# Forgetting attention: two row blocks at a time, values in passes of 256 columns

### What does this kernel compute?

```python
x, w_in, ...            # x (1, 512, 1024) float32
h = rmsnorm(x); z = h @ w_in + b_in            # split: mLSTM q, k, v, o, i, f; attention fq, fk, fv, ff; gates gm, gf
y_m = (mLSTM branch, 4 heads of 128)
# the part that the change touches: 8 heads of 64, Q_BLOCK = 128
cum = jnp.cumsum(log_f, axis=-1)
for blk in range(s // Q_BLOCK):
    lo, hi = blk * Q_BLOCK, (blk + 1) * Q_BLOCK
    logits = (q[:, :, lo:hi] @ k[:, :, :hi].T) * scale + (cum[:, :, lo:hi, None] - cum[:, :, None, :hi])
    p = softmax(where(causal mask, logits, -inf))
    out[lo:hi] = p @ v[:, :, :hi]
# then
mix = sigmoid(gm) * (y_m @ w_br_mlstm) + sigmoid(gf) * (y_f @ w_br_fox)
x = x + mix @ w_out
x = x + swiglu(rmsnorm(x), w_gate, w_up, w_down)     # D_FF = 2816
out = rmsnorm(x)
```

### Which lines change?

Two row blocks of one head pair make a group, eight groups in all. In each, TensorE makes both transpositions, then the logits of both steps of the next group, then the four mask products, then the fill, then the values of the group. In the values, a key block that both row blocks see is taken once for 256 columns; the last key block is taken for 128. pT now holds both row blocks and lies where q_m and k_m were, so the first copies no longer wait for `y_m`. Banks 2 to 6 and 1 form three pairs that logits and transpositions share in turn. The places of the fill, of the splits and of the tanh are set anew. Waits on the values' semaphore count groups.

```diff
@@ -178,12 +178,12 @@
         W = G + 8 * K
         work = [at(f"work{i}", [P, SEQ], F32, W + 2 * K * i) for i in range(6)]
         square_out = at("square_out", [P, D], F32, W + 8 * K)
-        pT = at("pT", [P, 2, SEQ], F32, W)
         R = W + 12 * K
         q_m = at("q_m", [P, H_M, SEQ], F32, R)
         k_m = at("k_m", [P, H_M, SEQ], F32, R + 8 * K)
         q_f = at("q_f", [P, KB, SEQ], F32, R + 16 * K)
         k_f = at("k_f", [P, KB, SEQ], F32, R + 24 * K)
+        pT = at("pT", [P, 2, ROWS, 2 * P], F32, R)
         o_gate = at("o_gate", [P, KB, SEQ], F32, R + 32 * K)
         ymT_hi = at("ymT_hi", [P, KB, SEQ], F32R, R + 40 * K)
         ymT_lo = at("ymT_lo", [P, KB, SEQ], F32R, R + 48 * K)
@@ -322,12 +322,13 @@
 
         def half_keys(tile, q, low):
 
-            blocks = tile[:, :, 0:(q + 1) * P].rearrange("p h (j t) -> p h j t", t=P)
-            return blocks[:, :, :, low * HALF_ARRAY:(low + 1) * HALF_ARRAY]
+            t = (q % 2) * P + low * HALF_ARRAY
+            return tile[:, :, 0:q + 1, t:t + HALF_ARRAY]
 
         def half_rows(bank, q):
 
             return bank[:, 0:2 * (q + 1) * HALF_ARRAY].rearrange("p (h j t) -> p h j t", h=2, t=HALF_ARRAY)
+
 
         def normed(hT, bank, i, r, half):
...
@@ -625,7 +626,7 @@
                     mo_tanh_of(h)
 
             def take_yfT_hi(hp):
-                act.wait_ge(fox_pv, ROWS * (hp + 1))
+                act.wait_ge(fox_pv, 2 * (hp + 1))
                 act.activation(yfT_hi[:, hp, :], psum[FOX_Y][:, :], ACT.Copy).then_inc(yfT_hi_ready, 1)
 
             def fox_softmax(v):
@@ -644,9 +645,9 @@
 
                 _, q = fox_pair(v)
                 act.wait_ge(fox_T, 2 * v + 2)
-                if v >= 1:
-                    act.wait_ge(fox_pv, v)
-                act.activation(half_keys(pT, q, 1), half_rows(psum[3], q), ACT.Copy).then_inc(fox_PT[1], 1)
+                if v >= 2:
+                    act.wait_ge(fox_pv, v // 2)
+                act.activation(half_keys(pT, q, 1), half_rows(psum[fox_T_bank(v, 1)], q), ACT.Copy).then_inc(fox_PT[1], 1)
 
             def gate_tanh_of(c, n, bank):
                 col = (V_GM, V_GF)[n // 2] + 2 * c + n % 2
@@ -666,19 +667,20 @@
             mo_tanh_of(3)
             fox_softmax(1)
             take_ymT_hi(2)
-            act.wait_ge(y_m, H_M)
-            for v in range(FOX_PAIRS):
-                if v >= ROWS and v % ROWS == 0:
-                    take_yfT_hi(v // ROWS - 1)
-                if v in TANH_AT:
-                    first_gate_tanh(TANH_AT.index(v))
-                fox_take_low(v)
-                if v == 0:
+            for g in range(FOX_GROUPS):
+                if g >= 2 and g % 2 == 0:
+                    take_yfT_hi(g // 2 - 1)
+                fox_take_low(2 * g)
+                fox_take_low(2 * g + 1)
+                if g in TANH_AT:
+                    first_gate_tanh(TANH_AT.index(g))
+                if g == 0:
                     take_ymT_hi(3)
-                if v in SPLIT_AT:
-                    split_hi(G_BR + AHEAD + SPLIT_AT.index(v))
-                if v + 2 < FOX_PAIRS:
-                    fox_softmax(v + 2)
+                if g + 1 < FOX_GROUPS:
+                    fox_softmax(2 * g + 2)
+                    fox_softmax(2 * g + 3)
+                if g in SPLIT_AT:
+                    split_hi(G_BR + AHEAD + SPLIT_AT.index(g))
             take_yfT_hi(KB - 1)
             for n in range(len(TANH_AT), 4):
                 first_gate_tanh(n)
@@ -1063,11 +1065,9 @@
             def fox_take_high(v):
                 _, q = fox_pair(v)
                 dve.wait_ge(fox_T, 2 * v + 1)
-                if v == 0:
-                    dve.wait_ge(y_m, H_M)
-                if v >= 1:
-                    dve.wait_ge(fox_pv, v)
-                dve.tensor_copy(half_keys(pT, q, 0), half_rows(psum[2], q)).then_inc(fox_PT[0], 1)
+                if v >= 2:
+                    dve.wait_ge(fox_pv, v // 2)
+                dve.tensor_copy(half_keys(pT, q, 0), half_rows(psum[fox_T_bank(v, 0)], q)).then_inc(fox_PT[0], 1)
 
             for h in range(H_M):
                 mask_stabiliser(h)
@@ -1096,22 +1096,26 @@
             fox_divide(1)
             take_ymT_lo(2)
             split_lo(G_MO + 3 + AHEAD)
-            for v in range(FOX_PAIRS):
-                if v == 0:
+            for g in range(FOX_GROUPS):
+                fox_take_high(2 * g)
+                if g == 0:
                     open_gate(3)
-                fox_take_high(v)
-                if v == 0:
+                fox_take_high(2 * g + 1)
+                if g + 1 < FOX_GROUPS:
+                    fox_row_max(2 * g + 2)
+                    fox_row_max(2 * g + 3)
+                if g >= 2 and g % 2 == 0:
+                    take_yfT_lo(g // 2 - 1)
+                if g == 0:
                     ymT_product(3)
-                if v >= ROWS and v % ROWS == 0:
-                    take_yfT_lo(v // ROWS - 1)
-                if 1 <= v < FOX_PAIRS - 1:
-                    fox_divide(v + 1)
-                if v + 2 < FOX_PAIRS:
-                    fox_row_max(v + 2)
-                if v == 0:
+                if g + 1 < FOX_GROUPS:
+                    fox_divide(2 * g + 2)
+                if g == 0:
                     take_ymT_lo(3)
-                if v in SPLIT_AT:
-                    split_lo(G_BR + AHEAD + SPLIT_AT.index(v))
+                if g + 1 < FOX_GROUPS:
+                    fox_divide(2 * g + 3)
+                if g in SPLIT_AT:
+                    split_lo(G_BR + AHEAD + SPLIT_AT.index(g))
             take_yfT_lo(KB - 1)
 
...
@@ -1463,14 +1467,17 @@
                     lane = H_M + 2 * hp + h2
                     pe.matmul(banks[h2][:, 0:n], pick[head, lane:lane + 1].to_broadcast([DH_F, P]), rows_both[head, cols],
                               start=False, stop=False)
+
+            def fox_mask(v):
+                _, q = fox_pair(v)
                 for h2 in range(2):
-                    pe.matmul(banks[h2][:, q * P:n], ident_b[:, :], mask_b[:, :], start=False,
+                    pe.matmul(psum[logit_bank(2 * v + h2)][:, q * P:(q + 1) * P], ident_b[:, :], mask_b[:, :], start=False,
                               stop=True).then_inc(logits, 1)
 
             def fox_transpose(v):
                 _, q = fox_pair(v)
                 for low in range(2):
-                    take(2 + low, (fox_PT[low], v + 1))
+                    take(fox_T_bank(v, low), (fox_PT[low], v + 1))
                 for h2 in range(2):
                     u = 2 * v + h2
                     pe.wait_ge(fox_norm, 2 * u + 2)
@@ -1478,26 +1485,28 @@
                         for low in range(2):
                             c = (h2 * (q + 1) + j) * HALF_ARRAY
                             half = slice(low * HALF_ARRAY, (low + 1) * HALF_ARRAY)
-                            ins = pe.transpose(psum[2 + low][:, c:c + HALF_ARRAY], probs[u % 4][half, j * P:(j + 1) * P],
+                            ins = pe.transpose(psum[fox_T_bank(v, low)][:, c:c + HALF_ARRAY], probs[u % 4][half, j * P:(j + 1) * P],
                                                ident[half, half])
                             if h2 == 1 and j == q:
                                 ins.then_inc(fox_T, 1)
 
-            def fox_values(v):
-
-                hp, q = fox_pair(v)
-                if v == 0:
+            def fox_values(g):
+
+                hp, q = fox_pair(2 * g)
+                q0 = q // 2 * 2
+                if g == 0:
                     pe.wait_ge(v_ready, 2 * ROWS)
-                for h2 in range(2):
-                    pe.wait_ge(fox_PT[h2], v + 1)
-                if v % ROWS == 0:
+                for low in range(2):
+                    pe.wait_ge(fox_PT[low], 2 * g + 2)
+                if g % 2 == 0:
                     take(FOX_Y, (yfT_lo_ready, hp + 1))
-                for j in range(q + 1):
+                for j in range(q0 + 2):
+                    t = P if j > q0 else 0
                     for h2 in range(2):
                         c = (2 * hp + h2) * DH_F
-                        last = pe.matmul(psum[FOX_Y][h2 * DH_F:(h2 + 1) * DH_F, q * P:(q + 1) * P],
-                                         v_f[:, j, c:c + DH_F], pT[:, h2, j * P:(j + 1) * P],
-                                         start=(j == 0), stop=(j == q))
+                        last = pe.matmul(psum[FOX_Y][h2 * DH_F:(h2 + 1) * DH_F, q0 * P + t:(q0 + 2) * P],
+                                         v_f[:, j, c:c + DH_F], pT[:, h2, j, t:2 * P],
+                                         start=(j == 0), stop=(j == q0 + 1))
                 last.then_inc(fox_pv, 1)
 
             def mo_columns(b, k0, k1):
@@ -1521,8 +1530,10 @@
                 mo_columns(h, 0, KD if h < H_M - 1 else 4)
             mlstm_values(3)
             fox_logits(0)
+            fox_mask(0)
             mo_columns(3, 4, KD)
             fox_logits(1)
+            fox_mask(1)
 
             def gate_piece(i):
 
@@ -1541,15 +1552,20 @@
```

(41 more changed lines are left out.)

### Where does the old version spend its time?

How to read it: one execution, slowest core, us unless ns; L and a number is a source line. 1 busy time by engine, 2 the same in 40 slices (tenths; PEclk the granted TensorE clock), 3 DMA queues, 4 the chain that set the end, 5 groups by cost and what they waited for, 6 DMA issues and landing times.

```text
span 774.5 us, 9676 instructions
## 1 busy us (share of the span) xinstructions
PE 765.9 (99%) x3927; PEld 631.2 (81%) x3927; DVE 373.0 (48%) x561; ACT 257.4 (33%) x423; POOL 24.0 (3%) x51
## 2 busy tenths in 40 slices
PE   9999999999999999999999999999999999999996
PEld 7988888888676888888879888888888888888885
DVE  5878544257977525335354444443333445223123
ACT  6454122344555323233243322322232322213121
POOL 5000000012000000000000000000000000000000
PEclk9999999999999999999999999999999999999999
DMA  8523333301111154133312422332233323322302
GB/s 247 149 97 110 108 105 122 100 14 43 56 55 57 55 173 153 55 109 108 111 53 82 137 87 76 109 109 80 83 110 109 109 90 116 120 68 85 121 1 108
DMA packets 61792, 75.11 MB, mean 97 GB/s; under 512 B 3682, under 2 KB 49842, under 8 KB 61748
## 3 DMA queue, kind: packets, MB, share of 16 engines
q1 hardware_dynamic: 61744, 74.50, 30.1%
q10 hardware_dynamic: 4, 0.00, 0.0%
HBM read 72.40 MB, written 2.10 MB: 96 GB/s over the span
## 4 chain that ended last, share of the span: by engine, by line
PE 72%; issue 1%; DVE 0%; ACT 0%; POOLq 0%; POOL 0%; ACTq 0%
PE bank L1235 23%; PE bank L1236 23%; PE bank L1237 23%; PE bank L1498 1%; PE bank L1460 1%; PE bank L1481 1%; PE bank L1467 0%; PE bank L1248 0%; PE bank L1464 0%; DVE w_lo L787 0%; ACT square_out L492 0%; ACT x L749 0%; DVE x L1207 0%; DVE work L953 0%; POOLq L153 0%
## 5 line engine op out<-in xcount | busy, mean ns | idle before, releaser
L787 DVE TENSOR_TENSOR w_lo<-stage,w_hi 128x1024 fp32r<-128x1024 f32 x125 | 152.5, 1223 | 233.7 <-ACT w_hi L511 225.0
L1235 PE MATMUL bank<-hT_hi,w_hi 128*128 128x512 f32 (+1 forms) x680 | 258.9, 381 | 0.6 <-DVE hT_lo L772 0.6
L1237 PE MATMUL bank<-hT_hi,w_lo 128*128 128x512 f32 (+1 forms) x680 | 256.2, 377 | 0.0
L1236 PE MATMUL bank<-hT_lo,w_hi 128*128 128x512 f32 (+1 forms) x680 | 256.2, 377 | 0.0
L511 ACT ACTIVATE w_hi<-stage 128x1024 fp32r<-128x1024 f32 x126 | 132.4, 1053 | 134.9 <-PE bank L1237 134.1
L1235 PEld LDWEIGHTS bank<-hT_hi,w_hi 128*128 128x128 f32 x680 | 128.0, 188 | 23.9 <-POOL w_lo L456 0.8
L1237 PEld LDWEIGHTS bank<-hT_hi,w_lo 128*128 128x128 f32 x680 | 127.9, 188 | 23.6
L1236 PEld LDWEIGHTS bank<-hT_lo,w_hi 128*128 128x128 f32 x680 | 128.1, 188 | 22.4
L1236 PE MATMUL bank<-w_lo,aT_hi 128*128 128x512 f32 x176 | 68.5, 389 | 0.0
L1235 PE MATMUL bank<-w_hi,aT_hi 128*128 128x512 f32 x176 | 68.5, 389 | 0.0
L1237 PE MATMUL bank<-w_hi,aT_lo 128*128 128x512 f32 x176 | 68.5, 389 | 0.0
(11 more groups left out here) (191 smaller groups left out, 737.9 us busy)
## 6 DMA issues: line engine op xcount, KB each, us to landing
stage<-in_w_in SPq DMA_DIRECT2D x21, 1024.0 KB, 5.2
stage<-in_w_gate SPq DMA_DIRECT2D x11, 1024.0 KB, 5.3
stage<-in_w_up SPq DMA_DIRECT2D x11, 1024.0 KB, 5.4
stage<-in_w_down SPq DMA_DIRECT2D x22, 512.0 KB, 4.4
stage<-in_w_out SPq DMA_DIRECT2D x4, 1024.0 KB, 5.0
x_nat<-in_x SPq DMA_DIRECT2D x4, 512.0 KB, 5.5
stage<-in_w_br_mlstm SPq DMA_DIRECT2D x4, 512.0 KB, 3.5
stage<-in_w_br_fox SPq DMA_DIRECT2D x4, 512.0 KB, 4.5
```

The source lines that it names most:

```text
L787: dve.tensor_tensor(ring(w_lo, g), staged(g), ring(w_hi, g).bitcast(F32), ALU.subtract).then_inc(lo_split, 1)
L1235: pe.matmul(o, a_hi, b_hi, start=first, stop=False)
L1236: pe.matmul(o, a_hi, b_lo, start=False, stop=False)
L1237: return pe.matmul(o, a_lo, b_hi, start=False, stop=last)
```

### How long did it take before?

| | us |
|---|---|
| median of three runs | 776.27 (775.97 to 776.55) |
| profiled execution | 776.31 |
| its span, first to last instruction | 774.5 |
| TensorE (PE) busy | 765.9 (99%) |
| VectorE (DVE) busy | 373.0 (48%) |
| ScalarE (ACT) busy | 257.4 (33%) |

### Did it help?

Change in run time: +0.67%.

The changed kernel took 781.50 us (median of six runs, 780.99 to 782.59) against 776.41 us before: ratio 1.0067, 95% interval 1.0056 to 1.0077.

What follows compares the result with a forecast made beforehand. The prediction took TensorE to set the time in the attention stage. From 776.41 us before, 4.2 us of new waits against 2.8 us of gain from fewer switches gave 777.6 us, range 773.8 to 780.5.

Steps and rivals of the forecast that it cites:

- TensorE sets the time in the stage: Attention stage: TensorE's value products idled only 0.3 us before the change, so its savings are gained and its waits lost.
- 256-column passes save no columns and gain only switches: Values in the attention stage: records stream at a rate set by columns, 0.054 us apart; only switching goes, 0.16 us each.
- The gain from fewer switches: TensorE, attention stage: eight switches fewer give 1.3 us; with the other switches of a round, up to 2.8 us.
- The wait in the fifth of the eight groups and behind it: Fifth group: TensorE waits about 2 us for VectorE's softmax work and eviction, about 0.7 us more for the second pair's divisions.
- the other groups' waits: Groups other than the fifth: perhaps 2 us of TensorE waits where splits, tanh and bank 7 stand in line.
- The sum itself: Attention stage: 4.2 us of new TensorE waits expected in all, set against 2.8 us of gain.

### Why the prediction had the right side and too small a size

The main cause of the slower time: after the change TensorE waits for VectorE's part of the softmax, for the divisions themselves or for what stands behind the row maxima in VectorE's queue. The logits of two steps (a group) are made in one burst, and their row maxima, exponentials and divisions have to be done before the next group can start; before, each step's softmax had the whole of the following step besides. With row maxima and divisions cut to 32 columns and all else kept, the changed kernel fell from 781.50 to 776.89 us, 4.6 of the 5.1 us that it had lost.

- That TensorE sets the time in the stage, so that a wait is lost in full, was right: the stage grew by 6.29 us in the profiled execution and the span by 6.3 us (774.5 to 780.8).
- That 256-column passes save no columns and gain only switches was right. 128-column records had stood 0.054 us apart; in the changed kernel twelve records of 256 columns and four of 128 took 1.67 us up to the next transposition, 28 x 0.054 = 1.51 us of it streaming and, as before, 0.16 us for the switch. The Trainium skill, page "TensorE: Matmul & The Clock Gate", section "Back-to-back issue gap", gives the isolated gap at full clock as the columns' time plus a small fixed part, 2.5 ns. By that, 128 columns at 2.4 GHz would stand 0.056 us apart, an estimate; the trace's 0.054 us agrees: a wider pass has next to nothing fixed to save. The kernel before with the wide passes alone took 776.95 us, no different from the kernel before without them.
- The gain from fewer switches, put at up to 2.8 us, was 2.6 us: the waits and the low clock listed below add up to 8.93 us, and the stage grew by 6.29 us only.
- The wait in the fifth of the eight groups and behind it, put at 2 + 0.7 us, was right in its sum: 1.45 us before its values, which wait for the eviction that stands behind four row maxima, and 1.27 us at the next transpositions. That over half of it would come before the values was not said.
- The term that failed was the other groups' waits, put at "perhaps 2 us" for splits, tanh and bank 7 standing in line. They came to 4.9 us: 0.95 us at the transpositions of group 1, 0.79 us between the logits of its two steps, 1.96 and 0.89 us at the transpositions of groups 2 and 5, and 0.27 us ahead of the fill in group 7. Bank 7, which ScalarE's tanh empties, cost the 0.27 us at most, and a split stood in VectorE's queue ahead of the copy for which the 0.79 us were waited; the other 3.8 us were of another kind. Three things were left out. First, grouping asks for the second step's transposition at once, where the kernel before asked one step later; that cost the start of groups 1 and 5, 0.95 and 0.89 us. In group 1 the divisions ran at the same times as before, and in group 5 they ended sooner after the first transposition than before (1.1 instead of 2.5 us). Second, mask products behind both steps' logits kept VectorE idle (6.7 us before row maxima, nothing before the change) and then late; putting each mask behind its own logits took 1.7 us off in a kernel in which two VectorE instructions had been moved ahead of the row maxima. Third, in group 2 the exponentials stood behind a copy whose input stood behind four row maxima; with that input moved ahead the time fell by 0.9 us only, since VectorE's divisions were still the last to come.
- The sum itself was short: the three waits named, 2 + 0.7 + 2 us, make 4.7 us and not the 4.2 us that were set against the gain.
- The low clock was not foreseen. In the profiled execution logits and masks of group 2 ran at a granted clock of 0.50 and took 3.88 instead of 2.53 us, 1.35 us more. How often it happens is open: single times of the changed kernel spread over 1.6 us, those of the kernel with the mLSTM product moved ahead of the row maxima over 0.14 us, and that one's profile shows full clock throughout the stage.

With 2.6 us gained and 7.6 us of waits the sum would have been 5.0 us instead of 1.4, near the measured 5.1. The low clock's 1.35 us on top give the 6.3 us of the profiled execution, which is no test, as the 2.6 us were taken from that execution.

### What carries over to other kernels?

Grouping steps on the engine that sets the time saves its switches, but it takes away the distance over which other engines' answers come back: list for each group what must be done between its last input and its next use, and sum it in the order of the slower engine's queue, with the burst in front. A wait removed by moving one instruction can come back in part at the next one, as long as the sum on that engine has not fallen (with the eviction moved ahead of the row maxima, 1.4 us gone before values, 0.8 us more before transpositions, and no gain in the median). Cut the suspected work on the other engine to see what the grouping would be worth without it: here, with VectorE's softmax cut to 32 columns and two VectorE instructions and the mask products moved forward, it was 1.3 us faster than the kernel before, where the changed kernel was 5.1 us slower.

### What was not expected of the hardware?

A short wait costs more than its idle time: in group 2, three waits of 0.23 + 0.89 + 0.24 us counted as 1.36 us stretched the transpositions by 1.96 us, as each time the whole length of the record ahead, about 0.23 us, goes by where records otherwise start 0.03 us apart: 3 x 0.2 = 0.6 us more.

TensorE's clock fell to 1.2 GHz for some 3 us although no single wait ahead of it was over 0.89 us; between 206 and 210 us it had been busy for 2.83 of 4 us, and from 207.62 to 210.53 us with transpositions alone. The Trainium skill describes such a thing on the page "TensorE: Matmul & The Clock Gate", section "A second HAM failure mode: psum-queue depth-cycling": small idles between groups of matmuls, often enough, let the clock change to and fro. The trace agrees only in part: it shows one fall and one return. The waits of groups 5 and 6, 1.45 and 1.27 us lost, did not bring it about: the clock there was 1.00, although TensorE was busy for only 2.02 of the 4 us from 236 to 240 us. What brings the fall about stays open.
